# V's projection in two column pieces, 258 and 86, instead of one matmul of 344 columns for each weight tile

## The chip, the cores and the metric

The kernel runs on one core of one Trainium2 chip. The time is device microseconds of that core for one launch. The kernel before has been timed twice, at 2503.55 us and 2508.92 us, so its median is 2506.24 us. Five engines work side by side: TensorE (PE for its matmuls, PEld for its weight loads), VectorE (DVE), ScalarE (ACT), GpSimd (POOL) and SyncE (SP), which issues DMA transfers. Each runs its own list of instructions and meets the others at semaphores.

## What is computed

The reference is one inference step of a two-layer decoder: 1024 prompt tokens and 8 sample tokens, model width 1024. Layer 0 is a state-space mixer and a feed-forward block. Between the layers the keys K and values V are computed once; layer 1 is differential attention over them, an output projection and another feed-forward block.

```
kv_in = rmsnorm(x, p["kv_norm"])
k = rope_partial((kv_in @ p["w_k"]).reshape(bsz, seqlen, N_HEADS, 2, HEAD_DIM), pos)
v = (kv_in @ p["w_v"]).reshape(bsz, seqlen, N_HEADS, 2 * HEAD_DIM)
...
q = rope_partial((h @ p["w_q"][j]).reshape(bsz, seqlen, N_HEADS, 2, HEAD_DIM), pos)
...
o = attend(q, k, v, pos, lam)
```

Here kv_in is 1032 tokens x 1024 features, and w_v is 1024 x 1024. All data are float32.

## The kernel before, in words

**Tiling.** Activations are held transposed, features on the 128 partitions and tokens along the row. The 1032 tokens are cut into NC = 3 chunks of CW = 344 columns; TB = 86 is a quarter of a chunk (lines 38, 39). The 1024 input features are KT = 8 tiles of 128. A weight *unit* is the block of w that makes 128 output features: 8 tiles of 128x128.

**Split matmuls.** For accuracy each dense product is made of three float32r matmuls for each weight tile: w_hi x act_hi, w_hi x act_lo and w_lo x act_hi. float32r is the type of w_hi, w_lo, act_hi and act_lo; the other matmuls of the program (state space, attention, transposes) take plain float32 operands, apart from a bf16 mask. The profile prints all 4-byte operands as f32. Function `dense` (L1755) runs the 8 x 3 = 24 matmuls of one unit and one chunk into one PSUM bank, each with a weight load of its own. All matmuls written through the helper `mm` are recorded at L1730.

**Projections.** `pair_of_units` (L1789) does one chunk for two units, in banks 2n and 2n+1, and raises `kv_ready` at its end. `projections(x, w)` (L2067) does the three chunks of a pair, where x counts output tiles: 0 to 7 are Q, 8 to 15 are K, 16 to 23 are V. Before a chunk it waits until DVE has emptied the two banks in the pair before (`kv_evicted`). V has 4 pairs, 12 chunks of pairs, 24 calls of `dense`, 576 matmuls.

**Weights.** SP loads raw units into four slots (L504, L511), and POOL splits each into w_hi and w_lo (`split`, L613, recorded at L618 and L621). POOL overwrites a slot when the matmuls have raised `w_used`: once at the first matmul of a pair's first chunk and once at the end of the first unit's last chunk.

**DVE in the V stage.** For each chunk of a pair DVE waits for `kv_ready`, scales both banks into `stage` (`evict`, L1159, recorded at L1162), and after every second chunk from the 20th to the 34th (counted from 0 over Q, K and V, the last being the 35th) it also runs `key_products(b)` (L1172) for one of the 8 sample tokens b = 0 to 7: two pages of cached keys times a query row (L1082), each reduced (L1178). This order is fixed by the program: the last chunk's two banks are emptied only after key_products(7).

**SP in the V stage.** `load_keys(b)` (L513) waits for the products of token b-1 and loads the query row and two pages. Tokens 0 to 3 are interleaved with the loads of units 101, 103, 105 and 107, each behind a wait for the split of the unit three before. Then come the first heads' keys and queries, tokens 4 to 7, and the first two heads' V rows (L550).

**After V.** PE waits until all 72 evictions are done (`kv_evicted`, L2215), then computes `scores(0, 0)`, `scores(0, 1)` and `values()` (8 transposes of V, L2094). ACT copies those to `vtok` (L983) and then takes the exponential (L1016) of the scores, for which DVE first finds the row maximum (L1578).

Of the kernel before, what the change touches and what calls it, by code (L numbers as in the profile page):

```python
# [30 lines left out]
P = 128  # L31
DM = 1024
KT = DM // P
# [3 lines left out]
NC = 3  # L37
CW = T // NC
TB = CW // 4
# [41 lines left out]
U_KVQ = U_FFN0 + 3 * FT  # L81
# [6 lines left out]
def build(nc, d):  # L88
    ctx = ExitStack()
    with ctx:  # L90
        top = [((nc.sbuf_base + 31) // 32) * 32]

        def place(name, shape, dt, at=None):

            size = int(np.prod(shape[1:])) * (2 if dt == BF16 else 4)
            size = (size + 31) // 32 * 32
            if at is None:
                at = top[0]
                top[0] += size
                return nc.alloc_sbuf_tensor_at(name, shape, dt, offset=at)  # L100
            off = at[0]
            at[0] += size
            assert at[0] <= at[1], (name, at)
            return nc.alloc_sbuf_tensor_at(name, shape, dt, offset=off)

        def sem(name):
            return ctx.enter_context(nc.semaphore(name))
# [6 lines left out]
        w_hi = place("w_hi", [P, 4, DM], F32R)  # L114
        w_lo = place("w_lo", [P, 4, DM], F32R)
# [31 lines left out]
        act_hi = place("act_hi", [P, KT, T], F32R)  # L147
        act_lo = place("act_lo", [P, KT, T], F32R)
# [131 lines left out]
        bank = [pair[i // 2][:, (i % 2) * 512:(i % 2) * 512 + 512] for i in range(8)]  # L280
# [6 lines left out]
        w_split, w_used = sem("w_split"), sem("w_used")  # L287
# [28 lines left out]
        kv_ready, kv_evicted, kv_roped = sem("kv_ready"), sem("kv_evicted"), sem("kv_roped")  # L316
# [1409 lines left out]
        def _(pe):  # L1726
            t_ = nc.tensor

            def mm(out, lhsT, rhs, start, stop):
                return t_.matmul(out, lhsT, rhs, start=start, stop=stop)  # L1730
# [24 lines left out]
            def dense(out, slot, n, rhs_hi, rhs_lo, first=False, arrive=None):  # L1755


                for k in range(KT):
                    if arrive is not None:
                        pe.wait_ge(arrive, k + 1)  # L1760
                    wh, wl = (w[:, slot, k * P:(k + 1) * P] for w in (w_hi, w_lo))
                    ah, al = rhs_hi[:, k, cs(n)], rhs_lo[:, k, cs(n)]
                    ins = mm(out, wh, ah, k == 0, False)
                    if first and k == 0:
                        ins.then_inc(w_used, 1)
                    mm(out, wh, al, False, False)
                    last = mm(out, wl, ah, False, k == KT - 1)
                return last
# [20 lines left out]
            def pair_of_units(n, u, ready, beside={}, release=True, arrive=None):  # L1789

                last = dense(bank[2 * n][:, 0:CW], u % 4, n, act_hi, act_lo, n == 0 and release, arrive)
                if n == NC - 1:
                    last.then_inc(w_used, 1)
                if (n, 0) in beside:
                    beside[n, 0]()
                dense(bank[2 * n + 1][:, 0:CW], (u + 1) % 4, n, act_hi, act_lo).then_inc(ready, 1)
                if (n, 1) in beside:
                    beside[n, 1]()  # L1800
# [3 lines left out]
            for j in range(XCH):  # L1804
                pe.wait_ge(nb_sq, j + 1)
                for g in range(GP // 2):
                    last = mm(bank[6][:, 0:UW], blk1[:], sqb[:, j % 2, g, :], j == 0 and g == 0,
                              j == XCH - 1 and g == GP // 2 - 1)
# [255 lines left out]
            ffn(0, 0, first_chunks, 2)  # L2064


            def projections(x, w):  # L2067

                pe.wait_ge(w_split, U_KVQ + x + 2)
                for n in range(NC):  # L2070
                    if w:
                        pe.wait_ge(at_lo, 24 * w + 8 * n + 8)
                    pe.wait_ge(kv_evicted, 3 * (x - 2) + 2 * n + 2)
                    pair_of_units(n, U_KVQ + x, kv_ready)

            pe.wait_ge(dn_added, DN0 + 264)
            first_pairs(U_KVQ, 1, kv_evicted, lambda s: 2 * s + 2, kv_ready,
# [2 lines left out]
            for x in range(4, 3 * KT - 2, 2):  # L2080
                projections(x, 2 if x == KT else 0)
                if x == KT:
                    pe.wait_ge(d_smp, KT)
                    for m in range(KT):
                        last = t_.transpose(pair[3][0:NS, m * P:(m + 1) * P], qS[:, m, :], ident[:])
                    last.then_inc(d_qt, 1)
            projections(3 * KT - 2, 0)


# [146 lines left out]
            def out_product(n, x, k):  # L2236
                slot = (U_O + x) % 4
                wh, wl = (w[:, slot, k * P:(k + 1) * P] for w in (w_hi, w_lo))
                ah, al = act_hi[:, k, cs(n)], act_lo[:, k, cs(n)]
                out = bank[2 * n + x][:, 0:CW]  # L2240
                mm(out, wh, ah, k == 0, False)
                mm(out, wh, al, False, False)
                return mm(out, wl, ah, False, k == KT - 1)
# [17 lines left out]
            for n in range(NC):  # L2261
                for x in range(2):
                    for k in (6, 7):
                        last = out_product(n, x, k)
# [169 lines left out]
```

## Time and profile before

| what | value |
|---|---|
| timed runs | 2503.55 and 2508.92 us, median 2506.24 us |
| span of the profiled execution, the one figure that the profile has of its own time | 2503.8 us |
| mean granted TensorE clock (1 is 2.4 GHz) | 0.991 |
| PE busy | 2435.2 us, 97% of the span |
| weight loads busy | 2360.8 us, 94% |
| DVE, ACT, POOL busy | 1230.4, 535.1, 648.3 us |

The profile is of one execution. A matmul and the load of the next weights overlap, and each record holds a latency beside the time in which the array is taken, so records of the same kind overlap one another too. The price of one instruction is therefore read from the distance between the starts of neighbours (the pitch), and not from the duration of a record. Where the timeline merges n instructions into one row, the row has the time from the first start to the last end, and the pitch is (that time minus one duration) / (n - 1).

### The profile page before, as it was taken

The page shows a single profiled execution, that of the slowest core. Times are in us where ns is not written, and L with a number is a line of the kernel's source. Part 1 is how long each engine was busy: PE and PEld are TensorE (multiplying, and loading weights), DVE is VectorE, ACT ScalarE, POOL GpSimd, SP SyncE. Part 2 cuts the span into 40 slices and gives each one's busy share as a digit, 9 for nine tenths or more (in the row PEclk, how much of TensorE's full clock was granted, in tenths as well). Part 3 has the DMA queues.
Part 4 walks back from the last instruction along what each step waited for, and adds up shares of the span by engine and source line. Part 5 has one row for each costly group of instructions (what it writes and reads, how often), then busy time and mean ns, then how long its engine had stood idle before and what let it go on. Part 6 is the DMA issues. An engine that isn't in the chain of part 4 may idle for free.

```text
span 2503.8 us, 41608 instructions
## 1 busy us (share of the span) xinstructions
PE 2435.2 (97%) x16854; PEld 2360.8 (94%) x16854; DVE 1230.4 (49%) x2150; ACT 535.1 (21%) x1107; POOL 648.3 (26%) x373
## 2 busy tenths in 40 slices
PE   7889999999999999999999899999999999999998
PEld 6889999999999999999999667689999999999998
DVE  9993243344343333465534677755334434333336
ACT  4442131000000000031100477732100000000003
POOL 0003233233223332233233000043322332333320
PEclk9899999999999999999999899999999999999999
DMA  3154111111111111112256454211111111111101
GB/s 121 38 157 146 51 51 43 43 51 51 36 50 51 51 48 37 51 51 92 78 194 180 137 150 116 68 35 51 44 41 51 51 43 43 51 51 51 41 28 69
DMA packets 95173, 174.82 MB, mean 70 GB/s; under 512 B 34714, under 2 KB 58778, under 8 KB 95010
## 3 DMA queue, kind: packets, MB, share of 16 engines
q1 hardware_dynamic: 88114, 156.70, 20.1%
q10 hardware_dynamic: 6896, 15.69, 1.9%
q8 instruction: 133, 2.18, 0.4%
q14 instruction: 30, 0.25, 0.0%
HBM read 148.54 MB, written 21.46 MB: 68 GB/s over the span
## 4 chain that ended last, share of the span: by engine, by line
PE 86%; DVE 8%; DMA 2%; issue 2%; ACT 1%; SPq 1%; POOL 0%; DVEq 0%; ACTq 0%; POOLq 0%
PE pair L1730 83%; PE pair L2150 1%; DMA kpg<-cache_k 1%; DVE nmx L1578 1%; DVE Vp L1082 1%; PE pair L1893 1%; DMA zn<-zblk 1%; DVE Vp L1379 0%; DVE wmix L1608 0%; DVE kpg L1082 0%; DVE G_im L1082 0%; DVE G_re L1082 0%; DVE G_t L1082 0%; DVE ublk L1082 0%; DVE stok L1178 0%
## 5 line engine op out<-in xcount | busy, mean ns | idle before, releaser
L1730 PE MATMUL pair<-act_hi,w_hi 128*128 128x344 f32 x3264 | 1047.8, 321 | 3.5 <-DVE act_lo L1693 1.8
L1730 PE MATMUL pair<-act_hi,w_lo 128*128 128x344 f32 x3264 | 1041.4, 319 | 0.0
L1730 PE MATMUL pair<-act_lo,w_hi 128*128 128x344 f32 x3264 | 1040.9, 319 | 0.0
L1730 PEld LDWEIGHTS pair<-act_hi,w_hi 128*128 128x128 f32 x3264 | 613.9, 188 | 5.4 <-DVE act_lo L1693 2.2
L1730 PEld LDWEIGHTS pair<-act_hi,w_lo 128*128 128x128 f32 x3264 | 613.6, 188 | 0.0
L1730 PEld LDWEIGHTS pair<-act_lo,w_hi 128*128 128x128 f32 x3264 | 612.1, 188 | 0.9
L618 POOL CAST w_hi<-w_raw 128x1024 fp32r<-128x1024 f32 x178 | 196.5, 1104 | 1475.9 <-issue 683.2
L621 POOL TENSOR_TENSOR w_lo<-w_raw,w_hi 128x1024 fp32r<-128x1024 f32 x178 | 433.2, 2434 | 32.1 <-POOL w_hi L618 32.1
L1082 DVE TENSOR_TENSOR gate<-pair,R 128x344 f32<-128x344 f32 x132 | 68.1, 516 | 597.1 <-PE pair L1730 597.1
L1082 DVE TENSOR_TENSOR X<-X,pair 128x344 f32<-128x344 f32 x528 | 259.2, 509 | 188.6 <-PE pair L1730 188.4
L1730 PE MATMUL pair<-hid_lo,w_hi 128*128 128x344 f32 x1056 | 338.6, 321 | 0.0
L1730 PE MATMUL pair<-hid_hi,w_lo 128*128 128x344 f32 x1056 | 338.3, 320 | 0.0
L1730 PE MATMUL pair<-hid_hi,w_hi 128*128 128x344 f32 x1056 | 338.1, 320 | 0.0
L898 ACT ACTIVATE gate<-gate 128x344 f32<-128x344 f32 x120 | 59.1, 492 | 1114.0 <-DVE gate L1082 1114.0
L1730 PEld LDWEIGHTS pair<-hid_hi,w_hi 128*128 128x128 f32 x1056 | 198.9, 188 | 0.2
L1730 PEld LDWEIGHTS pair<-hid_lo,w_hi 128*128 128x128 f32 x1056 | 198.8, 188 | 0.2
L1730 PEld LDWEIGHTS pair<-hid_hi,w_lo 128*128 128x128 f32 x1056 | 198.3, 188 | 0.0
L1082 DVE TENSOR_TENSOR hid_lo<-tmp,hid_hi 128x344 fp32r<-128x344 f32 x132 | 132.3, 1002 | 82.8 <-ACT hid_hi L900 75.3
L1578 DVE TENSOR_REDUCE nmx<-pair 128x1 f32<-128x896 f32 (+7 forms) x128 | 95.2, 750 | 53.1 <-PE pair L1730 52.9
L1016 ACT ACTIVATE prob<-pair,nmx 128x896 f32<-128x896 f32 (+7 forms) x128 | 94.0, 738 | 41.9 <-DVE nmx L1578 41.4
L1730 PE MATMUL pair<-kh,qd 64*128 64x512 f32 (+7 forms) x448 | 81.0, 460 | 11.8 <-ACT prob L1016 10.5
L1082 DVE TENSOR_TENSOR tmp<-tmp,gate 128x344 f32<-128x344 f32 x132 | 75.0, 568 | 34.3 <-ACT gate L708 18.0
(255 smaller groups left out, 1871.3 us busy)
## 6 DMA issues: line engine op xcount, KB each, us to landing
w_raw<-w SPq DMA_DIRECT2D x180, 512.0 KB, 3.4
kpg<-cache_k SPq DMA_DIRECT2D x16, 512.0 KB, 6.1
vpg<-cache_v SPq DMA_DIRECT2D x16, 512.0 KB, 6.9
qd<-qt SPq DMA_DIRECT2D x28, 256.0 KB, 5.4
ublk<-x_b SPq DMA_DIRECT2D x8, 576.0 KB, 8.0
X<-x_t SPq DMA_DIRECT2D x3, 1376.0 KB, 7.8
vt<-stage ACTq DMA_DIRECT2D x8, 516.0 KB, 6.4
z<-zblk SPq DMA_DIRECT2D x4, 1024.0 KB, 5.3
```

The lines of the kernel that those rows point to most:

```text
L618: g.tensor_copy(w_hi[:, r, :], w_raw[:, r, :]).then_inc(w_hi_done, 1)
L621: g.tensor_tensor(w_lo[:, r, :], w_raw[:, r, :], w_hi[:, r, :].bitcast(F32), ALU.subtract).then_inc(w_split, 1)
L898: a.activation(gate[:, n, :], gate[:, n, :], ACT.Silu).then_inc(gu_silu, 1)
L1016: a.activation(by_key(prob[:, v % 2, x, 0:2 * w]), by_bank(pair[x][:], w), ACT.Exp, bias=nmx[:, v % 2, x:x + 1], accum_out=sums[:, x, at:a ...
L1082: return v_.tensor_tensor(out, a, b, op)
L1578: v_.tensor_reduce(nmx[:, v % 2, x:x + 1], pair[x].rearrange("p (g n) -> p g n", g=2)[:, :, 0:w], axis=AXY, op=ALU.max, negate=True).then_ ...
L1730: return t_.matmul(out, lhsT, rhs, start=start, stop=stop)
L1893: t_.matmul(bank[at + g2][:, y * BW + c0:(y + 1) * BW], Gx[rows, pi, 1:NW, :].rearrange("p n h -> p (n h)"), state[rows], start=y == 0 and ...
L2150: last = t_.transpose(pair[2][:, kb * P:(kb + 1) * P], wmix[:, v % 2, kb * P:(kb + 1) * P], ident[:])
```

## The change

The diff adds two functions. `in_pieces` goes through columns 0 to 257 of the chunk for all 8 weight tiles (24 matmuls), then through columns 258 to 343 (24 matmuls again with the same weights). `value_units` does this for the two units of a pair and raises `w_used` and `kv_ready` at the same ends as `pair_of_units`. `projections` calls it for the four pairs of V. Q and K, DVE, ACT, POOL and SP are unchanged.

```diff
+            def in_pieces(out, slot, n, first):
+                last = None
+                for a, b in ((0, 3 * TB), (3 * TB, CW)):
+                    for k in range(KT):
+                        wh, wl = (w[:, slot, k * P:(k + 1) * P] for w in (w_hi, w_lo))
+                        cols = slice(n * CW + a, n * CW + b)
+                        ah, al = act_hi[:, k, cols], act_lo[:, k, cols]
+                        ins = mm(out[:, a:b], wh, ah, k == 0, False)
+                        if first and k == 0 and a == 0:
+                            ins.then_inc(w_used, 1)
+                        mm(out[:, a:b], wh, al, False, False)
+                        last = mm(out[:, a:b], wl, ah, False, k == KT - 1)
+                return last
+
+            def value_units(n, u):
+                last = in_pieces(bank[2 * n], u % 4, n, n == 0)
+                if n == NC - 1:
+                    last.then_inc(w_used, 1)
+                in_pieces(bank[2 * n + 1], (u + 1) % 4, n, False).then_inc(kv_ready, 1)
...
-                    pair_of_units(n, U_KVQ + x, kv_ready)
+                    if x >= 2 * KT:
+                        value_units(n, U_KVQ + x)
+                    else:
+                        pair_of_units(n, U_KVQ + x, kv_ready)
```

## Rows read from the trace of the kernel before

**Rows 1.** The page: TensorE's busy time, its granted clock in slices, the chain's shares.

```profile
PE 2435.2 (97%) x16854; PEld 2360.8 (94%) x16854; DVE 1230.4 (49%) x2150; ACT 535.1 (21%) x1107; POOL 648.3 (26%) x373
...
PEclk9899999999999999999999899999999999999999
...
PE 86%; DVE 8%; DMA 2%; issue 2%; ACT 1%; SPq 1%; POOL 0%; DVEq 0%; ACTq 0%; POOLq 0%
```

**Rows 2.** Busy time by window: length, engines (x instructions), clock, DMA share, GB/s.

```profile
1300.90:1391.00 90.10, 90.10 (x574) 89.84 (x572) 38.08 (x53) 0.00 (x0) 24.72 (x15) 1.00 0.66 199
1391.00:1396.20 5.20, 0.02 (x1) 0.00 (x0) 5.10 (x7) 0.00 (x0) 0.00 (x0) 0.89 0.49 199
1396.20:1397.20 1.00, 0.99 (x2) 0.51 (x4) 0.23 (x2) 0.16 (x1) 0.00 (x0) 0.50 0.18 70
1400.00:1620.00 220.00, 203.89 (x1823) 148.73 (x1820) 164.93 (x338) 158.08 (x393) 1.90 (x1) 0.97 0.40 112
```

**Rows 3.** Timeline of V's last 42 matmuls, the first and the last.

```profile
1384.27 0.32 PE L1730 MATMUL pair<-act_hi,w_hi 128*128 128x344 f32 x1
...
1390.70 0.32 PE L1730 MATMUL pair<-act_hi,w_lo 128*128 128x344 f32 x1
```

**Rows 4.** Groups of weight loads by form, over the whole span.

```profile
L1730 PEld LDWEIGHTS pair<-act_hi,w_hi 128*128 128x128 f32 x3264 | 613.9, 188 | 5.4 <-DVE act_lo L1693 2.2 <-DVE act_lo L1082 1.4 <-DVE X L1082 0.9
...
L1730 PEld LDWEIGHTS pair<-ident,W_ir 128*128 128x128 f32 x64 | 9.7, 192 | 0.0
...
L1730 PEld LDWEIGHTS pair<-ones,acc 128*86 128x86 f32 x96 | 9.0, 156 | 3.0 <-DVE acc L1082 3.0
...
L1730 PEld LDWEIGHTS pair<-dI,ident 128*32 128x32 f32 x64 | 7.2, 112 | 0.1
```

**Rows 5.** Timeline of plain float32 matmuls with 64 moving columns.

```profile
1432.45 0.53 PEld L1730 LDWEIGHTS pair<-pairsel,p 128*128 128x128 f32 x4
...
1432.90 0.30 PEld L1730 LDWEIGHTS pair<-pairsel,wnew 128*128 128x128 f32 x2
```

**Rows 6.** Timeline of float32 matmuls with 1 moving column, and the load behind them.

```profile
1425.32 0.30 PEld L1730 LDWEIGHTS pair<-ones,newl 128*128 128x128 f32 x2
...
1425.54 0.41 PEld L1730 LDWEIGHTS pair<-vtok,wT 128*128 128x128 f32 x3
```

**Rows 7.** Timeline of float32 matmuls with 136 and with 128 moving columns.

```profile
152.59 1.19 PE L1901 MATMUL pair<-ublk,TM 128*128 128x136 f32 x8
...
1452.71 1.50 PE L1730 MATMUL pair<-vtok,wT 128*128 128x128 f32 x12
```

**Rows 8.** Timeline of DVE at V's end.

```profile
1390.44 1.23 DVE L1082 TENSOR_TENSOR kpg<-kpg,qb 128x1024 f32<-128x1024 f32 x1 [4.20 <-DMA kpg<-cache_k]
...
1395.23 0.93 DVE L1162 SCALAR_TENSOR_TENSOR stage<-pair,R 128x344 f32<-128x344 f32 x2
```

**Rows 9.** Timeline of PE, ACT and DVE after V.

```profile
1396.21 2.08 PE L1730 MATMUL pair<-kh,qd_first 64*128 64x512 f32 x4 [5.19 <-DVE stage L1162]
...
1399.72 2.35 DVE L1578 TENSOR_REDUCE nmx<-pair 128x1 f32<-128x1024 f32 x2
...
1402.14 1.02 ACT L983 ACTIVATE vtok<-pair 128x1024 f32<-128x1024 f32 x1 [3.61 <-PE pair L2094]
1403.07 1.11 ACT L1016 ACTIVATE prob<-pair,nmx 128x1024 f32<-128x1024 f32 x1
```

**Rows 10.** The chain of waits in V's second half, pieces of SP and DMA.

```profile
1370.78 0.33 SPq L515
...
1384.43 0.33 SPq L515
...
1385.50 4.85 DMA kpg<-cache_k
```

**Rows 11.** Timeline of POOL: the split of a unit of V.

```profile
1323.48 1.04 POOL L618 CAST w_hi<-w_raw 128x1024 fp32r<-128x1024 f32 x1 [0.31 <-issue]
1324.70 2.40 POOL L621 TENSOR_TENSOR w_lo<-w_raw,w_hi 128x1024 fp32r<-128x1024 f32 x1 [0.18 <-POOL w_hi L618]
```

## The prediction

> **What bounds the kernel now.** I read the page first. TensorE is busy in 97% of the span, holds 86% of the chain of work that ended last, and runs at the full granted clock almost throughout [rows 1]. So an added TensorE instruction costs its full price, unless a wait nearby absorbs it. The window table shows V's stage as the densest kind of stretch: 574 matmuls in 90.10 us, PE busy in all of it, clock 1.00; behind it stand 5.20 us without PE work [rows 2]. That is 90.10 / 574 = 157 ns from start to start, and V's last 42 matmuls say the same, (1390.70 - 1384.27) / 41 = 157 ns [rows 3]. At 2.4 GHz, 344 columns at one a cycle are 143.3 ns, so 13.7 ns of each pitch are overhead. The duration printed, 0.32 us, is twice the pitch and is not a price.
>
> The hole behind V is not TensorE's own. DVE waited 4.20 us for a page of keys, worked through both pages of sample token 7, and only then, at 1395.23, took the last chunk's two banks; the scores started at 1396.21 [rows 8, 9]. The chain of waits runs back from there over the page's DMA and SP's loads for tokens 6 and 7, not over PE [rows 10]. So V's stage is paced by PE to its last matmul, at about 1391.0, but its exit is set by the chain of sample keys, 5.2 us later.
>
> **What the change adds.** V has 4 pairs x 3 chunks x 2 units x 8 tiles x 3 products = 576 matmuls, each with a load of 128 weight columns. After the change it has 576 of 258 columns and 576 of 86, and 1152 loads. The array work in columns is the same; what is new is 576 weight loads, and a piece so narrow that its load may no longer hide behind it.
>
> *The wide piece.* 258 columns at 2.4 GHz are 107.5 ns; with the same 13.7 ns of overhead it is 121.2 ns. The overhead looks like a fixed one: plain float32 matmuls of 136 columns have a pitch of (1.19 - 0.295) / 7 = 128 ns against 113.3 ns of streaming (two cycles a column), 14.6 ns over [rows 7] (one such record lasts 0.295 us). The lower bound is the load's pitch, 112.5 ns, found next.
>
> *The narrow piece.* 86 columns stream in 35.8 ns. No row has float32r matmuls under 344 columns, so the price comes from the nearest rows. Two short runs of plain float32 matmuls have nearly nothing to stream but full 128x128 weights. With 64 moving columns, four loads start from 1432.45 on and the fifth at 1432.90: 0.45 / 4 = 112.5 ns each, though even at two cycles a column they stream 53 ns [rows 5]. With one moving column two loads take 1425.54 - 1425.32 = 0.22 us, 110 ns each [rows 6]. So a load of 128 four-byte weight columns has a pitch of about 110 ns whatever follows it. Are float32r weights loaded like plain ones? The records of plain loads last 192, 156 and 112 ns for 128, 86 and 32 columns, a slope of (192 - 112) / 96 = 0.83 ns a column, one column in each cycle of 1.2 GHz, above a latency of 85 ns; V's own loads last 188 ns, hence 103 ns for 128 columns [rows 4]. They are loaded at the same slow rate. I take 112.5 ns for the narrow piece, bounds 103 and 115.
>
> *Sum.* 121.2 + 112.5 = 233.7 ns in place of 157.0: 76.7 ns more, times 576 = **44.2 us** more in V's stage. With the bounds (112.5 + 103 and 121.2 + 115) it is 33.7 to 45.6 us.
>
> *What the longer stage gives back.* The 12 chunks of V take 48 x 233.7 ns = 11.2 us each instead of 7.5. The key products come every second chunk, so every 22.4 us; the key chain needs about 13.7 us for a token (SP's query rows for tokens 6 and 7 were issued at 1370.78 and 1384.43) [rows 10]. So the chain, which lags now, catches up. Token 3's keys stand behind a split that waits for V's first pair, so they come 11 us later; from token 5 or 6 on DVE waits for PE and not for pages. Token 7's products fall behind chunk 34, ready at about 1424, and are done some 5 us later, before chunk 35 at 1435. Then the last chunk is emptied at once: two evictions of together 0.93 us [rows 8] and 0.1 us of semaphores replace the hole of 5.19 us [rows 9]. Gain **4.1 us**, bounds 0 (if a page is late again) and 4.2.
>
> *The clock behind the hole.* It was granted at 0.50 from 1396.20 on, after those 5.20 us of idleness [rows 2]. With 1 us of idleness it may stay at its upper level. Then the scores and transposes end earlier, and the first exponential, which sat behind the copy of V's transposes until 1403.07, could start when the first row maximum is done, halfway through the two that began at 1399.72, so at about 1400.9 [rows 9]. That is at most 2.1 us. I take **1 us**, bounds 0 and 2.1.
>
> *What costs nothing.* POOL splits a unit in 1.04 + 2.40 us with gaps [rows 11], 3.5 us in all, against 16.8 us of PE work for a unit afterwards (three chunks of 11.2 us for a pair of units); its slack grows. DVE's 38 us and POOL's 25 us in the stage [rows 2] lie in a stage that becomes longer, and their instructions don't change. The semaphores are raised at the same ends. PE's sequencer gets 1152 pairs of load and matmul at 112 to 121 ns apart; the attention's matmuls of 128 columns already come at (1.50 - 0.278) / 11 = 111 ns [rows 7].
>
> *Result.* 44.2 - 4.1 - 1.0 = 39.1 us. The profiled span of 2503.8 us would become 2542.9; the median of the runs lies 2.4 us above that span, and 2506.2 + 39.1 = **2545 us**, 1.6% more. The case's own range, with all bounds: from +33.7 - 6.3 = 27 to +45.6, so 2534 to 2552 us.
>
> **The rivals.**
>
> *Narrow float32r runs at plain float32's rate.* The program writes 288 matmuls of vtok and wT, and the trace has 576 records of 128 columns at 111 ns: plain float32 is worked off in two records, at 2 x 111 / 128 = 1.73 ns a column [rows 7]. If float32r has its fourfold rate only while enough columns stream, the 86-column piece costs 86 x 1.73 = 149 to 143.3 + 13.7 = 157 ns, the pair 270 to 278 ns, and V 65 to 70 us more; less 5.1 us given back that is +60 to +65 us: 2566 to 2571 us, slower by 2.5%. It decides from a narrow piece of about 132 ns on. For it speaks that no row shows float32r below 344 columns; against it, that nothing in the rows changes rate with width. Chance 0.14.
>
> *Loads hide after all, and only columns count.* Then the added cost is the second overhead at most, 576 x 13.7 = 7.9 us, or nothing, and the hole behind V shrinks by up to as much, as the key chain ends at 1396 anyway: 2505 to 2512 us. Rows 5 and 6 speak against it. The page "TensorE: Matmul & The Clock Gate" of the Trainium skill, section "Back-to-back issue gap", gives N / 2.4 + 2.5 ns for a single gap. By that, an estimate from the page, the two pieces would cost 110 + 38.3 ns against 145.8 ns, 2.5 ns more a tile and 1.4 us in all. The measured 157 ns for 344 columns and 110 ns for one column already leave it behind. Chance 0.05.
>
> *The clock falls in V's stage.* The narrow pieces leave the array streaming for 143.3 of 233.7 ns. At 1.2 GHz a tile's pieces would take 215 + 13.7 and 112.5 ns, 184 ns more than now, so up to 106 us, 2607 us if it held throughout. The attention, with its gaps, kept 0.97 [rows 2]. Chance 0.03.
>
> **How the numbers follow.** Load-bound narrow piece 0.77, the other cases 0.14, 0.05, 0.03, and 0.01 for anything else. A difference under 2%, about what a measurement of this kernel tells from no change, ends at 2556 us. Load-bound (2534 to 2552) and hidden loads are inside; the slow rate and the clock are outside: slower 0.18, same 0.81, faster 0.01. The load-bound case alone leaves more than 2 in 10 out, so the range also takes in the slow rate: 2534 to 2572 us.
>
> **What would show it.** In the profile after, V's stage lasts about 134 us with clock 1.00; the 86-column matmuls have a pitch of 112 ns with a load for each, the 258-column ones 121 ns. A pitch near 150 ns for the narrow ones is the slow rate, near 50 ns the hidden load. The idle time of PE before the first scores is about 1 us, with DVE waiting for PE and not for pages before its last evictions. Wrong would be my forecast if the wide piece, too, had another rate, or if the key chain still ended last.

## The result and the profile after

The changed kernel takes 2545.51 us (two runs, 2545.43 and 2545.59) against 2506.24 us: a ratio of 1.0155, 95% interval 1.0126 to 1.0184, so 39 us more, within 32 to 46 us. Run again among the experiments, the same kernel had 1.0152 (1.0131 to 1.0172). The forecast was 2545 us, with a range of 2534 to 2572. The span grew from 2503.8 to 2543.8 us.

The page after, in its totals and the granted clock by slice:

```profile
PE 2473.7 (97%) x17430; PEld 2400.9 (94%) x17430; DVE 1227.7 (48%) x2150; ACT 535.0 (21%) x1107; POOL 647.5 (25%) x373
...
PEclk9999999999999999999999999999999999999999
```

PE has 576 matmuls and 576 loads more than in [rows 1] (17430 against 16854 of each), and 38.5 us more of busy time. The other engines do what they did. The share of 97% is the same as before: only the length has changed.

The windows of V's stage and of what follows (length, engines with their instructions, clock, DMA share, GB/s):

```profile
1300.90:1434.20 133.30, 133.30 (x1152) 133.26 (x1150) 44.77 (x56) 0.00 (x0) 25.76 (x15) 1.00 0.45 143
1434.20:1435.30 1.10, 0.09 (x1) 0.00 (x0) 0.94 (x3) 0.00 (x0) 0.00 (x0) 1.00 0.00 0
1435.30:1436.30 1.00, 0.98 (x4) 0.46 (x6) 0.24 (x2) 0.15 (x1) 0.00 (x0) 0.75 0.18 70
1436.30:1437.30 1.00, 1.00 (x6) 0.55 (x4) 0.00 (x0) 1.00 (x1) 0.00 (x0) 0.50 0.97 260
```

Held against [rows 2], the stage of 90 us has become one of 133 us, still without a gap and at clock 1.00, and the hole of 5.20 us behind it has become one of 1.1 us. Then comes the half clock, a little later than before, but it comes.

The timeline inside V's stage, first PE where the 258-column piece ends and the 86-column piece begins, then two weight loads of a narrow piece with 15 loads left out between them:

```profile
1429.83 0.28 PE L1730 MATMUL pair<-act_lo,w_hi 128*128 128x258 f32 x1
...
1431.39 0.29 PE L1730 MATMUL pair<-act_hi,w_lo 128*128 128x258 f32 x1
1431.51 0.20 PE L1730 MATMUL pair<-act_hi,w_hi 128*128 128x86 f32 x1
...
1431.76 0.29 PE L1730 MATMUL pair<-act_hi,w_hi 128*128 128x86 f32 x1
...
1434.00 0.29 PE L1730 MATMUL pair<-act_hi,w_lo 128*128 128x86 f32 x1
...
1303.65 0.19 PEld L1730 LDWEIGHTS pair<-act_hi,w_lo 128*128 128x128 f32 x1
...
1305.44 0.19 PEld L1730 LDWEIGHTS pair<-act_hi,w_hi 128*128 128x128 f32 x1
```

The price of a matmul is its pitch, the distance between neighbouring starts. The wide piece: 13 steps from 1429.83 to 1431.39, **120 ns** each. The narrow one: 20 steps from 1431.76 to 1434.00, **112 ns** each, though its streaming is 36 ns. The loads keep the same step: 16 from 1303.65 to 1305.44, 112 ns. The narrow records also last as long as the wide ones (0.29 and 0.28 us, the first narrow one 0.20): so the durations don't show the price. A reading that fits is that a record holds the matmul's wait for its weights: the first narrow matmul, whose load ran beside the wide one ahead of it, has the short record.

DVE at V's end, and its waits between 1300 and 1450 us (in total, times, longest):

```profile
1423.20 0.94 DVE L1162 SCALAR_TENSOR_TENSOR stage<-pair,R 128x344 f32<-128x344 f32 x2 [10.12 <-PE pair L1730]
1424.06 1.22 DVE L1082 TENSOR_TENSOR kpg<-kpg,qb 128x1024 f32<-128x1024 f32 x1
...
1434.32 0.94 DVE L1162 SCALAR_TENSOR_TENSOR stage<-pair,R 128x344 f32<-128x344 f32 x2 [5.41 <-PE pair L1730]
```

```profile
DVE stage L1162 <- PE pair L1730: 74.2, 11, 10.2
...
DVE kpg L1082 <- DMA kpg<-cache_k: 15.8, 3, 10.1
```

In [rows 8] DVE waited for a page of keys before token 7's products. Now it waits for PE (10.12 us), the page has long been there, the products start at once, and DVE again waits for PE (5.41 us) before the last two banks. A chunk is 1434.32 - 1423.20 = 11.1 us.

The chain of waits from there (start, length, what):

```profile
1289.99 144.30 PE pair L1730 x1221
...
1434.32 0.95 DVE stage L1162 x2
...
1440.14 1.02 ACT vtok L983
1441.16 1.10 ACT prob L1016 x2
```

and the start of the first exponential in ACT's timeline:

```profile
1441.06 1.11 ACT L1016 ACTIVATE prob<-pair,nmx 128x1024 f32<-128x1024 f32 x1
```

Sample keys and SP have left the chain: it is PE through the whole stage. The first exponential starts at 1441.06 (the chain counts it only from the end of the copy before it, 1441.16), 38.0 us later than in [rows 9].

### The profile page after: what moved, and what is told of

Read it like the earlier page. It is cut to its first block, busy times and chain, and to the rows that moved or that the text cites. A ratio compares the mean times of both kernels' runs of the same rounds, so it can differ in the third digit from the quotient of the medians.

```text
span 2543.8 us, 42760 instructions
## 1 busy us (share of the span) xinstructions
PE 2473.7 (97%) x17430; PEld 2400.9 (94%) x17430; DVE 1227.7 (48%) x2150; ACT 535.0 (21%) x1107; POOL 647.5 (25%) x373
## 4 chain that ended last, share of the span: by engine, by line
PE 89%; DVE 7%; issue 2%; ACT 1%; DMA 1%; SPq 0%; DVEq 0%; ACTq 0%
PE pair L1730 86%; PE pair L2173 1%; DVE nmx L1578 1%; DVE Vp L1082 1%; DMA zn<-zblk 1%; DVE wmix L1608 1%; DVE Vp L1379 0%; PE pair L1893 0%; DVE G_im L1082 0%; DVE G_re L1082 0%; DVE G_t L1082 0%; DVE ublk L1082 0%; DMA ublk<-x_b 0%; ACT wT L990 0%; ACT prob L1016 0%
## 5 line engine op out<-in xcount | busy, mean ns | idle before, releaser
L1730 PE MATMUL pair<-act_hi,w_hi 128*128 128x344 f32 (+2 forms) x3456 | 1096.7, 317 | 3.8 <-DVE act_lo L1693 1.8
L1730 PE MATMUL pair<-act_hi,w_lo 128*128 128x344 f32 (+2 forms) x3456 | 1089.8, 315 | 0.0
L1730 PE MATMUL pair<-act_lo,w_hi 128*128 128x344 f32 (+2 forms) x3456 | 1089.5, 315 | 0.0
L1730 PEld LDWEIGHTS pair<-act_hi,w_hi 128*128 128x128 f32 x3456 | 651.8, 189 | 5.5 <-DVE act_lo L1693 2.0
L1730 PEld LDWEIGHTS pair<-act_hi,w_lo 128*128 128x128 f32 x3456 | 651.4, 188 | 0.0
L1730 PEld LDWEIGHTS pair<-act_lo,w_hi 128*128 128x128 f32 x3456 | 650.1, 188 | 0.9
L1162 DVE SCALAR_TENSOR_TENSOR stage<-pair,R 128x344 f32<-128x344 f32 x72 | 33.6, 510 | 152.3 <-PE pair L1730 146.2
```

The lines of the kernel that those rows point to most:

```text
L1162: v_.scalar_tensor_tensor(stage[:, slot + x, cs(n)], bank[b + x][:, 0:CW], scale, R[:, cs(n)], ALU.mult, ALU.mult).then_inc(kv_evicted, 1)
```

## The experiments

There are two theories of the price: **load-bound** (a matmul costs the larger of its streaming and its own weight load, 111 ns for 128 columns of float32r) and **rate-bound** (narrow float32r matmuls stream more slowly). Four kernels tell them apart, two show what the order of the matmuls does, three look at the exit of the stage, and two are repeats. Each ratio is to the kernel before as it was timed beside that kernel, with medians of 2506.4 to 2509.2 us.

### Two halves of 172 columns

```diff
-                for a, b in ((0, 3 * TB), (3 * TB, CW)):
+                for a, b in ((0, 2 * TB), (2 * TB, CW)):
```

> The changed kernel with V's chunks cut into 172 and 172 columns instead of 258 and 86. Theory (a float32r matmul costs the larger of its own load of 128 weight columns, about 111 ns, and its columns / 2.4 GHz plus 13 ns): 172 columns would stream in 85 ns, so both pieces are bound by the load, 2 x 111 = 222 ns a tile instead of 231; V's stage about 128 us instead of 133, about 2540 us in all, 5 us less than the changed kernel. Rival (a narrow float32r matmul streams at a lower rate: the 98 ns above the overhead for 86 columns are 1.14 ns a column): 172 columns cost 209 ns, the pair 418 ns, V's stage about 241 us, 2650 us in all. Rival (plain float32's rate, 1.67 to 1.73 ns a column, under some width): 287 to 310 ns each, far over 2650 us.

Measured: 2536.1 us, ratio 1.0117 (1.0088 to 1.0147). A window of the stage:

```profile
1321.00:1341.00 20.00, 20.00 (x181) 20.00 (x181) 1.88 (x4) 0.00 (x0) 6.83 (x4) 1.00 0.35 121
```

181 matmuls of 172 columns touch these 20 us, the first and the last in part, so they are 111 ns each: twice the columns of the narrow piece for the same price. The rate theories wanted 209 ns or more and fall. The time is 4 us under the 2540 us expected, less than the interval of the ratio (7 us either way) can tell.

### 316 and 28 columns

```diff
-                for a, b in ((0, 3 * TB), (3 * TB, CW)):
+                for a, b in ((0, 316), (316, CW)):
```

> The changed kernel with V's chunks cut into 316 and 28 columns. Theory (price set by the load): the narrow piece stays at 111 ns although it has a third of the columns, the wide one costs 316 / 2.4 + 13 = 145 ns, 256 ns a tile; V's stage about 147 us, about 2559 us in all, 14 us MORE than the changed kernel though the second piece is smaller. Rival (a narrow matmul pays for its columns at a lower rate): 28 x 1.14 + 13 = 45 ns for the narrow piece, 190 ns a tile, V's stage about 109 us, 2521 us in all, less than the changed kernel.

Measured: 2574.4 us, ratio 1.0270 (1.0240 to 1.0300). The direction is that of the load theory, against the rival's 2521 us, but 15 us are over. The timeline shows a run of wide matmuls at two speeds, then narrow ones, and at the end of the stage the last narrow one, the first scores and the first exponential:

```profile
1341.11 0.47 PE L1730 MATMUL pair<-act_lo,w_hi 128*128 128x316 f32 x1
1341.38 0.47 PE L1730 MATMUL pair<-act_hi,w_lo 128*128 128x316 f32 x1
...
1343.34 0.31 PE L1730 MATMUL pair<-act_lo,w_hi 128*128 128x316 f32 x1
1343.49 0.32 PE L1730 MATMUL pair<-act_hi,w_lo 128*128 128x316 f32 x1
...
1345.20 0.26 PE L1730 MATMUL pair<-act_hi,w_hi 128*128 128x28 f32 x1
...
1345.98 0.26 PE L1730 MATMUL pair<-act_lo,w_hi 128*128 128x28 f32 x1
...
1463.02 0.26 PE L1730 MATMUL pair<-act_hi,w_lo 128*128 128x28 f32 x1
1464.31 1.13 PE L1730 MATMUL pair<-kh,qd_first 64*128 64x512 f32 x4 [1.03 <-DVE stage L1162]
...
1469.07 1.11 ACT L1016 ACTIVATE prob<-pair,nmx 128x1024 f32<-128x1024 f32 x1 [0.55 <-DVE nmx L1578]
```

```profile
1340.00:1343.00 3.00, 3.00 (x13) 3.00 (x13) 0.94 (x2) 0.00 (x0) 2.13 (x2) 0.50 0.49 199
...
1345.00:1347.70 2.70, 2.70 (x26) 2.70 (x25) 0.00 (x0) 0.00 (x0) 0.00 (x0) 1.00 0.87 279
...
1347.60:1350.60 3.00, 3.00 (x22) 3.00 (x22) 0.00 (x0) 0.00 (x0) 0.00 (x0) 1.00 0.90 276
```

The 28-column matmuls keep 0.78 / 7 = 111 ns, as the load wants. The wide ones have a pitch of 0.27 us at granted clock 0.50, and 0.15 us once it is back at 1.00. What PE had done before the fall was 24 matmuls of 28 columns in a row; it had not been idle. That does not always bring the clock down. The stage has 24 such rows of narrow matmuls. After 10 of them about half of the next 24 wide matmuls came at the slow pitch; after 13, as from 1347.6 on, none did; and the last row, at V's end, was followed by 1.03 us of idleness and by scores at clock 1.00. About 12 slow matmuls x 0.12 us x 10 times are 14 us, an estimate, and account for nearly all of the 15 us over. This is the forecast's third rival, the clock that falls in V's stage, in a kernel with a narrower piece than the change.

### Half of the weight columns in the narrow piece

```diff
                     for k in range(KT):
-                        wh, wl = (w[:, slot, k * P:(k + 1) * P] for w in (w_hi, w_lo))
+                        wh, wl = (w[:, slot, k * P:k * P + m] for w in (w_hi, w_lo))
...
-                        ins = mm(out[:, a:b], wh, ah, k == 0, False)
+                        ins = mm(out[0:m, a:b], wh, ah, k == 0, False)
```

Here m is 64 in the narrow piece and 128 in the wide one; the other two matmuls are cut in the same way. The kernel leaves out half of the output features of the narrow piece.

> The changed kernel (258 and 86 columns), but the 86-column matmuls load only 64 of their 128 weight columns and so make only half of the output features of that piece; the other half of V's last 86 columns of each chunk is left out. Theory (the load sets the price of the narrow piece): a load of 64 columns takes about 64 / 1.2 + 4 = 58 ns, more than the 36 + 13 = 49 ns of streaming, so the narrow piece costs about 58 ns instead of 111, V's stage is 576 x 53 = 30 us shorter, about 2515 us in all. Rival (price by moving columns or by instruction): the narrow piece stays at 111 ns and the time at 2545 us.

Measured: 2515.2 us, ratio 1.0025 (1.0009 to 1.0041). Narrow matmuls, and the group of their loads:

```profile
1341.21 0.23 PE L1730 MATMUL pair<-act_hi,w_hi 128*64 128x86 f32 x1
...
1342.37 0.23 PE L1730 MATMUL pair<-act_hi,w_lo 128*64 128x86 f32 x1
```

```profile
L1730 PEld LDWEIGHTS pair<-act_lo,w_hi 128*64 128x64 f32 x184 | 25.4, 138 | 0.0
```

Twenty steps from 1341.21 to 1342.37 are 58 ns each: with the same 86 moving columns the price fell from 112 to 58 ns, in step with the load (a record of 138 ns for 188). The edit halves the output rows together with the weight columns, but the matmul's streaming of 36 ns is the same, and the price went with the load. Together with the halves of 172 columns this shows that the load sets it. The Trainium skill, page "TensorE: Matmul & The Clock Gate", section "LDWEIGHTS (loading the stationary operand)", states P / 1.2 ns for P weight columns; an estimate from the page is 107 and 53 ns for 128 and 64. The traces have 112 and 58, about 5 ns above it in both cases.

### The narrow piece in bf16

```diff
                         ah, al = act_hi[:, k, cols], act_lo[:, k, cols]
+                        if a:
+                            wh, wl, ah, al = (x.bitcast(BF16)[:, 1::2] for x in (wh, wl, ah, al))
```

> The changed kernel (258 and 86 columns), but the 86-column matmuls read weights and activations as bf16, the upper halves of the same float32 words; the lower halves of both are left out in that piece, so its precision is less. Theory (the load sets the price): bf16 loads of 128 columns have records of 104 ns in this kernel against 188, that is 84 ns less, so the load takes about 25 ns and the narrow piece costs its streaming, 36 + 13 = 49 ns instead of 111; the pair 169 ns, V's stage about 98 us, 2509 us in all. Rival (a floor for each load and matmul of any type at about 110 ns, by the instruction and not by the load's bytes): unchanged at 2545 us. A strided bf16 read may make the load slower than 25 ns; then the narrow piece lies between 49 and 111 ns.

Measured: 2504.1 us, ratio 0.9993 (0.9980 to 1.0006).

```profile
1341.71 0.20 PE L1730 MATMUL pair<-act_hi,w_hi 128*128 128x86 bf16 x1
...
1342.53 0.20 PE L1730 MATMUL pair<-act_hi,w_lo 128*128 128x86 bf16 x1
```

```profile
L1730 PEld LDWEIGHTS pair<-act_hi,w_lo 128*128 128x128 bf16 x192 | 18.9, 98 | 0.0
```

Twenty steps from 1341.71 to 1342.53: 41 ns for the same 86 columns and 128 weight columns, 5 ns over the streaming. So the slow load belongs to the four-byte type; the estimate of 107 ns above does not hold for these bf16 weights, and the measured 41 ns decides. The 49 ns expected were too high, since the overhead of some 13 ns that wide float32r matmuls have is not a fixed cost of any matmul. The stage, from K's last eviction to V's last, takes 1394.2 - 1299.4 = 94.8 us, 165 ns a pair of pieces against 157 for 344 columns at once. The hole behind V is 1.0 us instead of 5.2, and the first exponential comes 5.8 us after V's last chunk with the clock kept at 1.00, so the split costs nothing measurable.

### The same matmuls, wide and narrow in turn

```diff
+                                ins = one(n, u, 0, 0, 3 * TB, k, p)
...
+                                one(n, u, 1, 3 * TB, CW, k, p)
...
+                                narrow = one(n, u, 0, 3 * TB, CW, k, p)
+                                wide = one(n, u, 1, 0, 3 * TB, k, p)
```

The first two lines are the pass in which unit 0 is wide and unit 1 narrow, the last two the other pass; `one(n, u, x, a, b, k, p)` is product p of weight tile k on columns a to b of unit x.

> The changed kernel with another order inside a chunk: each 258-column matmul of one unit is followed by an 86-column matmul of the other unit (in the other bank), then the roles are swapped; same matmuls, same loads. Theory (a load starts when the matmul ahead of it starts and there is only one spare set of weights, so each matmul costs the larger of its load, 111 ns, and its streaming): a wide and a narrow one together still cost 120 + 111 = 231 ns, V's stage 133 us, 2545 us. Rival (a wide matmul can hide the loads of two that follow): about 120 + 49 ns a pair, V's stage 97 us, 2510 us.

Measured: 2545.6 us, ratio 1.0153 (1.0130 to 1.0175), the same as the change.

```profile
1321.00:1341.00 20.00, 20.00 (x173) 20.00 (x173) 1.88 (x4) 0.00 (x0) 6.25 (x4) 1.00 0.22 79
```

173 matmuls touch these 20 us, so a wide and a narrow one take 20 / 172 x 2 = 233 ns; from K's last eviction to V's last the stage takes 1435.3 - 1300.8 = 134.5 us, 1.0 us more than in the changed kernel. The rival's 169 ns are out: in turn as in rows a wide matmul covers one load and not two.

### 316 and 28 columns in turn

The edit is that of the last kernel with 316 for 3 * TB.

> As e4_alternate, with pieces of 316 and 28 columns. In e2_316 the 28-column matmuls stood 24 in a row and the granted clock was 0.83 to 0.93 in the windows of V's stage, time 2574 us instead of the 2559 us that the load's price gave. Theory (the clock fell because 24 nearly empty matmuls, 2.7 us, follow one another): spread out among wide ones they leave the clock at 1.00, a pair costs 146 + 111 = 257 ns, V's stage 148 us, about 2559 us. Rival (the clock follows the stage's mean streaming share, 143 of 257 ns): the clock falls here too and the time is about 2574 us or more.

Measured: 2554.5 us, ratio 1.0188 (1.0167 to 1.0210), 20 us less than with the same pieces in rows of 24. The forecast was 2559 us.

```profile
1321.00:1341.00 20.00, 20.00 (x158) 20.00 (x157) 1.88 (x4) 0.00 (x0) 4.88 (x4) 1.00 0.15 57
```

The clock is at 1.00 in each of the 20 us windows up to 1441, and a pair costs 20 / 157 x 2 = 255 ns. The mean work of the stage is that of the 316 and 28 columns above; only the order differs. From K's last eviction to V's last the stage takes 1446.9 - 1298.9 = 148.0 us here and 1463.3 - 1300.1 = 163.2 us in rows. So 15 of the 20 us are the price of the order, and the low clock seen only in rows accounts for them; the other 5 us lie outside the stage or in the spread of two runs each.

### The stall put back behind the changed stage

```diff
                         dve.wait_ge(kv_ready, 3 * p + n + 1)
+                        if 3 * p + n == 35:
+                            key_products(7)
                         evict(n, 2 * n, slots[kvq_tile][0], HD ** -0.5 if kvq_tile < KT else 1.0)
...
-                        if 3 * p + n >= 20 and n % 2 == p % 2 and 3 * p + n < 36:
+                        if 3 * p + n >= 20 and n % 2 == p % 2 and 3 * p + n < 34:
```

> The changed kernel with the stall put back by hand: DVE waits for V's last chunk, then runs key_products(7) (4.9 us), and only then empties the last two banks. Theory (the change gave back 4.1 us of hole and about 1 us behind it): PE's idle time before the first scores grows from 1.0 to about 5.9 us and the time by 5 to 6 us, to about 2551 us. Rival (what follows V has slack of its own and the hole was never on the path): unchanged at 2545.5 us.

Measured: 2549.7 us, ratio 1.0180 (1.0159 to 1.0202), 4.2 us over the change; the intervals overlap, so the weight lies on the trace.

```profile
1438.13 2.08 PE L1732 MATMUL pair<-kh,qd_first 64*128 64x512 f32 x4 [5.80 <-DVE stage L1162]
...
1445.04 1.11 ACT L1016 ACTIVATE prob<-pair,nmx 128x1024 f32<-128x1024 f32 x1
```

The idle time is 5.80 us, and the exponential comes 12.7 us after V's last chunk was ready (1432.37, when DVE began the products) against 1441.06 - 1434.32 = 6.7 us in the changed kernel's first profile and 7.9 us in its repeat. What the change gave back at the exit is lost again when the stall is back.

### Keys later in the kernel before

```diff
-                        if 3 * p + n >= 20 and n % 2 == p % 2 and 3 * p + n < 36:
+                        if 3 * p + n >= 20 and n % 2 == p % 2 and 3 * p + n < 34:
                             key_products((3 * p + n - 20) // 2)
+                    if p == 11:
+                        key_products(7)
```

> The kernel before, with only DVE's order changed at V's end: key_products(7) comes after the eviction of the last chunk's two banks instead of before it. Theory (the hole behind V is DVE's order and the chain of sample keys, and the change filled it for free): PE's idle time before the first scores shrinks from 5.2 to about 1.1 us; the products (4.9 us) then run beside the first scores, so the first row maximum comes at about 1398 and the first exponential at about 1399.5 instead of 1403.1; 3 to 4 us less than before, ratio about 0.9985. Rival (the products only move the wait: the row maximum waits for DVE instead): no gain, ratio 1.000.

Measured: 2504.5 us, ratio 0.9991 (0.9981 to 1.0000).

```profile
1389.14 0.94 DVE L1162 SCALAR_TENSOR_TENSOR stage<-pair,R 128x344 f32<-128x344 f32 x2 [5.36 <-PE pair L1732]
1390.00 1.21 DVE L1082 TENSOR_TENSOR kpg<-kpg,qb 128x1024 f32<-128x1024 f32 x1
```

```profile
1390.76 1.13 PE L1732 MATMUL pair<-kh,qd_first 64*128 64x512 f32 x4 [1.65 <-DMA vT<-vt]
...
1397.31 1.11 ACT L1016 ACTIVATE prob<-pair,nmx 128x1024 f32<-128x1024 f32 x1 [2.33 <-DVE nmx L1580]
```

The hole is down to 1.65 us; the exponential waits for the row maximum (2.33 us) now, and comes 8.2 us after V's end (1389.1) instead of 12.0 (1403.07 against 1391.05). So the hole of [rows 9] was indeed DVE's order, and about 3.8 us are to be had in the kernel before too, without any split. The time shows 1.9 us of it, at the edge of what 11 runs can tell, where 3 to 4 us had been expected.

### Narrow piece first

```diff
-                for a, b in ((0, 3 * TB), (3 * TB, CW)):
+                for a, b in ((3 * TB, CW), (0, 3 * TB)):
```

> The changed kernel with the pieces in the other order, 86 columns first and 258 after. In the changed kernel the granted clock was 0.50 within 1 us of the first scores, though PE had been idle for 1.0 us only; in e4_alternate, whose V stage ends with alternating pieces, it stayed at 1.00 there. Theory (the 24 narrow matmuls at V's end, 2.7 us, are what brought the clock down): with wide matmuls last the first scores run at 1.00, the first exponential comes about 1.2 us sooner after V's end, V's stage is unchanged at 133 us; 1 us less in all, ratio to the changed kernel 0.9995. Rival (the hole of 1 us does it): the clock falls to 0.50 as before and the time is the same.

Measured: 2543.8 us, ratio 1.0141 (1.0124 to 1.0158). Beside it, from the same comparison, the changed kernel again: 2545.4 us, ratio 1.0152 (1.0131 to 1.0172). The times don't tell them apart. The traces do, PE and ACT of the narrow piece first, then the same rows of the repeated change:

```profile
1435.21 1.13 PE L1730 MATMUL pair<-kh,qd_first 64*128 64x512 f32 x4 [1.03 <-DVE stage L1162]
...
1439.98 1.11 ACT L1016 ACTIVATE prob<-pair,nmx 128x1024 f32<-128x1024 f32 x1 [0.55 <-DVE nmx L1578]
```

```profile
1434.15 2.08 PE L1730 MATMUL pair<-kh,qd_first 64*128 64x512 f32 x4 [1.03 <-DVE stage L1162]
...
1441.06 1.11 ACT L1016 ACTIVATE prob<-pair,nmx 128x1024 f32<-128x1024 f32 x1
```

After the same 1.03 us of idleness the first four score matmuls take 1.13 us with wide matmuls last in V (clock 1.00), and 2.08 us with narrow ones last (clock 0.50). The exponential comes 5.8 us after V's last chunk (1434.2) in the first case, 7.9 us (1433.2) in the second. In the change's first profile the clock fell too, counted from V's end about 1 us later than in the repeat.

The fall goes with these two profiles, but the narrow matmuls at the end are not shown to be its cause. After the same 1.03 us of idleness the clock stayed at 1.00 up to the first exponential in all seven other kernels that have this hole, with the exponential 5.8 us after V's last chunk: narrow first and both alternating orders, but also the halves of 172 columns, and the three that like the change end with 24 narrow matmuls, of 28 columns, of 64 weight columns and of bf16. The kernel with 28 columns speaks against the theory most plainly, as its matmuls at the end have the fewest columns. With one profile of each kernel but two of the change, what decides stays open.

### The changed kernel and the one before, again

> The changed kernel once more, for its ratio and for the stage after the attention (transposes of O and the first output products): there the profile of the change had a granted clock of 0.89 and took 2.6 us more than before. If the change causes that, it is there again; if it is a matter of the single execution, this one shows about 29 us and 1.00 as the kernel before did.

> The kernel before once more, for the same question: a stage after the attention of 29.1 us with clock 1.00 again, or one that differs from execution to execution by 2 to 3 us without any change.

Measured: the changed kernel 2545.4 us, as given above; the kernel before 2508.0 us in one run.

The copies by ACT behind the transposes of O, first and last start, in the change's first profile and in the repeat (ACT's rows print the float32r output as fp32r, as POOL's do; only PE's rows print it as f32):

```profile
L1055 ACT ACTIVATE act_hi<-pair,gsub x16: 672/688/696, 1673.2 to 1702.0; 128x512 fp32r<-128x512 f32 x16
```

```profile
L1055 ACT ACTIVATE act_hi<-pair,gsub x16: 674/688/692, 1674.9 to 1701.2; 128x512 fp32r<-128x512 f32 x16
```

28.8 us in the first, 26.3 us in the repeat; the kernel before had 26.4 us in both of its profiles. Over all traces the stage has one of two lengths: 28.6 to 28.8 us in four (the change, the two halves, half weights, narrow first), 26.3 to 26.4 us in the other nine. In the change's first profile the clock was granted at 0.50 from 1675 to 1681 us. Since the same kernel shows both, it belongs to the execution. Why the long one appeared only among kernels with split pieces, in four of ten, and in none of the three with V's matmuls whole, stays open; it may be chance.

## Why the prediction was right, and where it was not

**What bounds the stage.** Right: PE without a gap through V's stage, so the price of the loads went straight into the time.

**The wide piece**, 121.2 ns: measured 120. The term is right; its reason, one fixed overhead on each matmul, is not general, as the bf16 piece has 5 ns.

**The narrow piece**, 112.5 ns: measured 112. This was the step on which the forecast turned, and it was right in its mechanism. Two short runs of plain float32 matmuls with 64 and 1 moving columns [rows 5, 6] and the slope of the load records [rows 4] gave the price of a float32r matmul that no row showed. The halved weights and the bf16 piece show the cause, and the halves of 172 columns exclude the rates.

**The sum**, 44.2 us: from K's last eviction to V's last chunk the stage went from 1391.05 - 1300.58 = 90.5 us to 1434.32 - 1300.87 = 133.4 us, 43.0 us more (1391.05 is the end of V's last matmul and the 0.03 us that DVE took behind it in the changed kernel). That is 231.7 ns for a pair of pieces instead of 233.7, and 576 times the difference are the missing 1.2 us.

**The hole**, 4.1 us: from 5.19 to 1.03 us, 4.16. The chain of sample keys caught up, with token 3's still late and token 7's early. Putting the stall back, and taking it out of the kernel before, both agree on the trace.

**The clock behind the hole**, 1 us: this step failed. It said that with 1 us of idleness the clock may stay at its upper level. It fell all the same, to 0.50, in both profiles of the changed kernel. In seven other kernels it stayed up after the same idleness, so 1 us of it does not bring the clock down by itself; what does is open. Kept up, the clock gives back 2.1 us (5.8 us from V's end to the exponential against 7.9), the upper bound that the forecast had named. From DVE's last eviction to the exponential the kernel before took 7.8 us, the change 6.7 us in its first profile and 7.9 us in the repeat: a gain of 1.1 us where the clock fell 1 us later, and none where it fell at once. That the first agrees with the 1 us forecast is luck.

**Behind the steps.** Up to the first exponential the changed kernel is 38.0 us later, of which 0.3 us are V's later begin. The span grew by 40.0. The other 2.0 us are the attention, 1.1 us shorter, the stage of O's transposes, 2.4 us longer in that execution, and 0.7 us behind it; no step held these. So 39.1 us against a measured 39.3 us of medians is closer than the steps deserve, which is luck: the interval of the ratio alone is 14 us wide.

**The rivals.** The slow rate for narrow float32r (0.14) and the hidden load (0.05) are excluded by the pitches. The clock that falls in V's stage (0.03) did not occur at 86 columns, but in rows of 28, where it cost about 15 us. The event was real, and the forecast had no row by which to tell how near it was. Its reason, the time in which the array does not stream, is not enough: with 316 and 28 columns in turn that time is as long, and the clock stayed at 1.00.

## What to carry to other kernels

In these kernels a matmul with a load of its own cost the larger of its streaming, with some overhead, and its weight load. With four-byte weights of 128 columns the load was 112 ns, so a piece below some 240 columns pays for columns that it doesn't have (an estimate, 112 ns less the overhead of 13 ns at 2.4 GHz). Splitting one matmul of 344 into 258 and 86 cost 74 ns for each. Read the price of a load from any matmul with few moving columns in the trace, even one of another stage, and from the pitch of the starts, never from the records' durations. And a longer stage can fill a hole behind it: look for which chain ended last at its exit before adding the price.

## What was not expected of the hardware

- The clock went to 0.50 while PE was never idle, after 10 of the 24 rows of 24 matmuls of 28 columns, and the stage was 15 us longer than with the same matmuls in turn with wide ones, which kept 1.00.
- After 1.03 us of idleness the clock fell in both profiles of the changed kernel and stayed up in seven other kernels, one of which ends its stage with narrower matmuls still. What decides is not shown.
- A bf16 matmul of 86 columns read with a stride of two has a pitch of 41 ns, 5 ns over its streaming, against 12 to 14 ns over it for float32r of 258 and 344 columns.
